# A decoder layer with an RG-LRU and dilated attention: rotated q and k and most of x transposed by DMA, six projection banks, and the convolution's first tap on ScalarE

## The chip, the cores and the metric

The kernel runs on the 8 cores of one Trainium2 chip. Each core computes one of the 8 sequences of the batch, with no traffic between cores. A core has a matrix engine (TensorE, PE in the profile), a vector engine (VectorE, DVE), a scalar engine (ScalarE, ACT), GpSimd (POOL) and an engine that only issues DMAs (SyncE, SP); each works through its own queue in order and waits on semaphores. The metric is the device time of the slowest core in microseconds; lower is better.

## The reference

Per sequence (2048 positions, 1024 channels, f32), with shift, scale and gate from a conditioning vector:

```python
h = rms_norm(x, norm_pre) * (1.0 + scale) + shift
xa, ga, q, k, v, gb = split(h @ w_in)              # six groups of 512 columns
xa = causal_depthwise_conv(xa, conv_w, conv_b)     # width 4
ya = rms_norm(rg_lru(xa, ...) * silu(ga))          # two block-diagonal gates, then h[t] = a[t] h[t-1] + u[t]
qh, kh = rotary(q) * 64 ** -0.5, rotary(k)         # 8 heads of 64
att = three windows (128, 1), (512, 4), (2048, 16) of causal attention, weighted by their denominators
yb = rms_norm(att * silu(gb))
x = x + gate * rms_norm(concat(ya, yb) @ w_out)
```

Matrix products take bf16 operands, except the two gates of the recurrence in f32.

## The kernel before

The work has four parts: a start that loads weights and forms shift and scale (to about 56 us), the projection stage, attention in 76 items (from about 311 us), and the output projection (from about 434 us). Everything about the change lies in the projection stage.

**Tiles.** x is read in blocks of 128 positions, four blocks to a tile. A block is normalised with positions on the partitions (`x_square`, `x_rstd`, `x_norm`; VectorE writes `xn`), and the projections need it with channels on the partitions: `x_transpose` makes 32 transposes of 128x128 on TensorE for a tile, into PSUM, and ScalarE (`hT_even`) and VectorE (`hT_odd`) each read half of them, multiply by the scale, add the shift and write `hT` in bf16.

**Slots.** The stage is written out by hand as 16 slots. Slot s projects 128 channels of xa and of ga over the 512 positions of tile s // 4 (`in_proj`), and some `fill` projections out of the table `FILL`: q and v in slots 0 to 7, k from slot 8, gb from slot 9. Beside it run, at a distance of slots, the convolution of slot s (`conv`, four taps on VectorE; `XC` holds two results), its two gates at the start of slot s + 1 (`gates`, TensorE), their tanh on ScalarE (`lru_gates`), the input of the recurrence in slot s + 2 (`lru_input`), the scan in slot s + 3 (`lru_scan`). Tile 1, 2 and 3 of x are normalised in slots 0, 2 and 4 (`XN_SLOT`) and transposed in slots 1, 3 and 5 (`XT_SLOT`).

**Banks.** Of the eight PSUM banks, 0 and 1 hold the gates, 2 to 5 take the projections in turn, and 6 and 7 take the transposes in turn. `turn` makes TensorE wait until the projection four before was read.

**q and k.** A block of q or k is a projection with positions on the partitions. VectorE rotates it out of PSUM (`rotary`: two products, then a sum into `QR`, a ring of two), TensorE transposes it with four 128x128 transposes (`qk_transpose`), and ScalarE copies the result into `QT` (positions sorted by their remainder of 16) or `KT` (`evac_qk`).

**Other queues.** SP issues x's loads as soon as the buffer before was normalised, then the gate's weights, and late the store of v to DRAM and its two loads back in other orders. GpSimd copies the last three columns of each convolution input (`tail`), and loads the projection weights.

Of the kernel before, what the change touches and what calls it, by code (L numbers as in the profile page):

```python
# [53 lines left out]
GN_SLOT = 12  # L54

# [3 lines left out]
PROJ = [(s, p) for s in range(NS) for p in range(2 + len(FILL[s]))]  # L59
# [3 lines left out]
def build_program():  # L63
# [15 lines left out]
    with contextlib.ExitStack() as st:  # L79
# [34 lines left out]
        o_wbd = alloc(1024)  # L114
# [9 lines left out]
        wbd = f32v(o_wbd, 1024).rearrange("p (g m) -> p g m", g=8)  # L124
# [30 lines left out]
        QR = [b16v(o_t + 3328 + i * 256, 512) for i in range(2)]  # L155
# [81 lines left out]

        def pbank(s, p):
            return bank(2 + PROJI[s, p] % 4)
# [16 lines left out]
        TR = [("x", 0, 0), ("x", 0, 1)]  # L256
        for s_ in range(NS + 1):
            if s_ in XT_SLOT:
                TR += [("x", XT_SLOT[s_], p) for p in range(4)]
            TR += [("qk", i) for i in before(s_)]  # L260
            if s_ == GN_SLOT:
                TR += [("gn", 0), ("gn", 1)]
            TR += [("qk", i) for i in here(s_)]
        TRI = {u: i for i, u in enumerate(TR)}
        TRI["x", 0, 2], TRI["x", 0, 3] = -6, -5

        def tr_bank(u):
            return 6 + TRI[u] % 2 if TRI[u] >= 0 else 6 + TRI[u]

        def transpose_read(u):  # L270

            if u[0] == "x":
                return [("v_hT" if u[2] % 2 else "a_hT", 4 * u[1] + 2 * (u[2] // 2) + 2)]
            if u[0] == "gn":
                return [("v_gnb", u[1] + 1)]
            return [("a_qk", u[1] + 1)]


# [55 lines left out]
        def _(sp):  # L334
# [66 lines left out]
        def _(pool):  # L401
# [928 lines left out]
```

## Time and profile before

| | |
|---|---|
| Median of 3 runs | 506.12 us (504.85 to 506.81) |
| Profiled execution | 504.4 us, span of its slowest core 502.9 us |
| Spans of the eight cores | 499.2 to 502.9 us |
| Busy: TensorE, VectorE, ScalarE, GpSimd | 387.4, 370.9, 354.6, 59.0 us |
| Projection stage | 68.9 (first gates) to 311.2 us |

The page is one profiled execution on the slowest core. The busy time of an engine says how much of the span it worked; what held the kernel at a place is read from who waited for whom there. A line such as L1105 is a line of the kernel as printed above.

### The profile page before, as it was taken

Reading aid. Unit: us, or ns where it says so; the run is one execution under the profiler, and the core shown is the slowest. Engines: PE = TensorE matmul, PEld = TensorE weight load, DVE = VectorE, ACT = ScalarE, POOL = GpSimd, SP = SyncE. Lnnn points to the kernel's source line nnn. Section 1 sums busy time; section 2 is a strip of 40 time slices with the busy share of each in tenths; the row PEclk is TensorE's granted clock in tenths of the full one; section 3 lists DMA queues with packets and bytes.
Section 4 is the critical chain, followed back from the end, with each engine's and each line's share of the span. In section 5 each row is a group of like instructions: output and inputs, shape, how many; then the busy total and the mean of one; then the engine's idle time right before and its main releaser. Section 6 shows DMA issues by size and latency. Waiting matters only on the chain.

```text
span 502.9 us, 10453 instructions; the slowest of 8 cores (499.2 to 502.9 us)
## 1 busy us (share of the span) xinstructions
PE 387.4 (77%) x3596; PEld 198.7 (40%) x3596; DVE 370.9 (74%) x513; ACT 354.6 (71%) x558; POOL 59.0 (12%) x76
## 2 busy tenths in 40 slices
PE   0024689959858995989979768778978888997994
PEld 0024334424323442334434323445555665543441
DVE  1586748486686878898889855689688897577776
ACT  3110578977978987586877797987778998755552
POOL 1022000000000010000000000024244544500000
PEclk9999999969979999799999999766789999998999
DMA  8999955050020256022180004400460000466796
GB/s 231 335 324 210 210 100 153 0 167 2 1 83 2 72 104 119 1 84 52 34 206 5 2 0 177 160 2 3 75 96 3 3 5 1 128 207 209 284 299 214
DMA packets 15779, 54.86 MB, mean 109 GB/s; under 512 B 1648, under 2 KB 3824, under 8 KB 14064
## 3 DMA queue, kind: packets, MB, share of 16 engines
q1 hardware_dynamic: 12960, 45.81, 29.1%
q0 software_dynamic: 2768, 8.39, 10.1%
q8 instruction: 30, 0.49, 0.4%
q14 instruction: 21, 0.17, 0.1%
HBM read 52.10 MB, written 10.49 MB: 124 GB/s over the span
## 4 chain that ended last, share of the span: by engine, by line
PE 32%; ACT 21%; DVE 19%; issue 13%; DMA 11%; SPq 1%; POOL 1%; DVEq 1%; ACTq 0%; POOLq 0%
DMA big<-x 11%; PE ps L700 9%; PE ps L536 6%; PE ps L517 4%; ACT big L900 4%; PE ps L657 3%; DVE big L1203 3%; PE ps L531 3%; DVE big L1109 3%; PE ps L628 2%; ACT L784 2%; DVE big L1139 2%; ACT big L720 2%; ACT big L784 1%; DVE big L1141 1%
## 5 line engine op out<-in xcount | busy, mean ns | idle before, releaser
L536 PE MATMUL ps<-big 128*128 128x512 bf16 x384 | 92.6, 392 | 8.8 <-DVE big L1141 8.8
L900 ACT ACTIVATE big<-ps 128x1024 bf16<-128x1024 f32 x76 | 75.0, 1028 | 10.1 <-PE ps L628 9.9
L1203 DVE TENSOR_TENSOR big<-big 128x1024 bf16<-128x1024 bf16 x76 | 63.2, 867 | 16.6 <-ACT big L900 16.4
L517 PE MATMUL ps<-big 128*128 128x512 bf16 x256 | 64.7, 408 | 8.1 <-ACT big L734 4.3
L657 PE MATMUL ps<-big 128*64 128x128 bf16 (+2 forms) x1136 | 59.1, 245 | 12.2 <-DVE big L1203 9.8
L700 PE MATMUL ps<-big 128*128 128x512 bf16 x256 | 57.6, 387 | 3.5 <-DVE big L1260 3.5
L536 PEld LDWEIGHTS ps<-big 128*128 128x128 bf16 x384 | 37.5, 100 | 55.2 <-issue 17.4
L628 PE MATMUL ps<-big 64*128 64x32 bf16 (+1 forms) x984 | 45.5, 225 | 7.8 <-ACT big L900 5.9
L517 PEld LDWEIGHTS ps<-big 128*128 128x128 bf16 x256 | 25.0, 103 | 52.6 <-issue 30.1
L628 PEld LDWEIGHTS ps<-big 64*128 64x128 bf16 x984 | 33.0, 137 | 30.7 <-issue 30.7
L493 PE MATMUL ps<-big 128*128 128x128 bf16 x128 | 11.9, 269 | 39.8 <-DVE big L1005 38.0
L657 PEld LDWEIGHTS ps<-big 128*64 128x64 bf16 x1136 | 32.4, 120 | 21.1 <-issue 17.3
L1087 DVE SCALAR_TENSOR_TENSOR big<-big 128x512 f32<-128x512 f32 x48 | 36.1, 751 | 5.7 <-DVE big L1087 0.5
L700 PEld LDWEIGHTS ps<-big 128*128 128x128 bf16 x256 | 25.2, 99 | 35.5 <-issue 6.9
L465 POOL TENSOR_TENSOR big<-big 128x512 f32<-128x512 f32 x16 | 26.4, 1651 | 80.8 <-DVE big L1215 80.8
L440 POOL COPY big<-big 128x3 f32<-128x3 f32 x16 | 3.4, 212 | 246.9 <-DVE big L1087 246.9
L531 PE MATMUL ps<-big 128*128 128x512 bf16 x128 | 29.8, 379 | 0.0
L720 ACT ACTIVATE big<-big 128x1024 bf16<-128x1024 f32 x16 | 16.7, 1049 | 16.3 <-DMA big<-x 16.3
L493 PEld LDWEIGHTS ps<-big 128*128 128x128 bf16 x128 | 10.5, 123 | 43.3 <-issue 43.3
L1145 DVE TENSOR_TENSOR big<-big 128x512 bf16<-128x512 f32 x32 | 22.2, 692 | 5.4 <-DVE big L1141 5.0
L1005 DVE TENSOR_SCALAR big<-big 128x1024 bf16<-128x1024 f32 x16 | 11.0, 749 | 18.7 <-ACT big L726 18.7
L1014 DVE SCALAR_TENSOR_TENSOR big<-big 128x2048 f32<-128x2048 f32 x7 | 16.5, 2351 | 10.1 <-DMA big<-w_ada 9.9
(120 smaller groups left out, 636.8 us busy)
## 6 DMA issues: line engine op xcount, KB each, us to landing
big<-x SPq DMA_DIRECT2D x32, 512.0 KB, 6.0
big<-w_ada SPq DMA_DIRECT2D x8, 1024.0 KB, 18.9
out<-big SPq DMA_DIRECT2D x15, 512.0 KB, 3.1
big<-w_att POOLq DMA_DIRECT2D x4, 1024.0 KB, 14.2
big<-w_ada SPq DMA_DIRECT2D x8, 512.0 KB, 4.7
big<-vscr SPq DMA_DIRECT2D x2, 2048.0 KB, 9.8
big<-w_lru POOLq DMA_DIRECT2D x8, 256.0 KB, 29.2
vscr<-big SPq DMA_DIRECT2D x1, 2048.0 KB, 13.4
```

The lines of the kernel that those rows point to most:

```text
L465: pool.tensor_tensor(out=YB4[j], in0=TN, in1=sgb[:, j, ch * 512:(ch + 1) * 512], op=ALU.mult).then_inc(sem("p_yb"), 1)
L493: ins = pe.transpose(out=pb[:, kk * 512 + b * 128:kk * 512 + (b + 1) * 128], in_=xn[b][:, (2 * p + kk) * 128:(2 * p + kk + 1) * 128], iden ...
L517: ins = pe.matmul(o, lhsT=WX[g][:, cj, kc, :], rhs=hT[:, kc, tc * 512:(tc + 1) * 512], start=(kc == 0), stop=(kc == 7))
L531: ins = pe.matmul(o, lhsT=W_[:, kc, cj * 128:(cj + 1) * 128], rhs=hT[:, kc, tc * 512:(tc + 1) * 512], start=(kc == 0), stop=(kc == 7))
L536: ins = pe.matmul(o, lhsT=hT[:, kc, i * 128:(i + 1) * 128], rhs=W_[:, kc, :], start=(kc == 0), stop=(kc == 7))
L628: ins = pe.matmul(bank(sb_ + a, lo, hi), lhsT=lh, rhs=rh, start=True, stop=True)
L657: ins = pe.matmul(of, lhsT=lh, rhs=rh, start=fresh[what, a], stop=False, skip_group_check=True)
L700: ins = pe.matmul(bank(b0 + h), lhsT=yT[:, ec, blk * 128:(blk + 1) * 128], rhs=woutb[:, ec, h * 512:(h + 1) * 512], start=(ec == 0), stop= ...
L720: act.activation(out=xn[b], in_=xs[b], func=AF.Square, accum_out=smc(SM_SS + 4 * tc + b)).then_inc(sem("a_ss"), 1)
L900: act.activation(out=Pt[pt], in_=view(ps[:, sb_ * 512:sb_ * 512 + 1], [[512, 2], [1, 512]]), func=AF.Exp, scale=0.125).then_inc(sem("a_e"), 1)
L1087: dve.scalar_tensor_tensor(out=C_, in0=X[:, 1 + k:513 + k], scalar=ppc(PP_CONVW + cj * 4 + k), in1=C_, op0=ALU.mult, op1=ALU.add).then_inc ...
L1203: dve.tensor_tensor(out=pv, in0=pv, in1=mview, op=ALU.mult).then_inc(sem("v_p"), 1)
```

## The change

1. x's tiles 1 to 3: as soon as a block of `xn` is written, SP issues a DMA that transposes it straight into `hT`; VectorE then modulates `hT` in place, eight instructions for a tile (`modulate`), in slots 1, 3 and 5 behind the convolution. TensorE transposes tile 0 alone.
2. q: SP writes each rotated block to a buffer in DRAM (`qscr`), its rows sorted, and when four are there transposes the 512 rows by one DMA into `QT`. k: SP transposes each block by DMA from `QR` into `KT`. `QR` is a ring of four. TensorE's `qk_transpose` and ScalarE's `evac_qk` go.
3. The projections of slots 0 to 13 take six banks in turn (2 to 7), those of 14 and 15 four.
4. The convolution's first tap with its bias is computed by ScalarE from PSUM (behind the plain copy `evac_xa`); VectorE keeps three taps.
5. SP's queue is written by slots: q and k out, the gate's weights, x's transposes each followed by the next load of x, the store of v in slot 8. The gate matrices are packed in half the space.

```diff
+V_SLOT = 8
-PROJ = [(s, p) for s in range(NS) for p in range(2 + len(FILL[s]))]
+PROJ = [(s, p) for s in range(NS) for p in list(range(2 + min(2, len(FILL[s])))) + (["gn0", "gn1"] if s == GN_SLOT else []) + list(range(4, 2 + len(FILL[s])))]
...
-            for t in range(4, NB):
+            for t in range(4, 8):
...
+            def qk_out(i):
+                kind, blk = QK[i]
+                c, u = blk // 4, blk % 4
+                sp.wait_ge(sem("v_qr"), i + 1)
+                if kind == "q":
+                    sp.dma_start(out=AP(qscr_d.tensor, (512 * c + 8 * u) * 512, [[512, 8], [32 * 512, 16], [1, 512]]), in_=QR[i % 4]).then_inc(sem("ld_qr%d" % (i % 4)), 16)
+                else:
+                    if blk == 0:
+                        sp.wait_ge(sem("ld_hT"), 192)
+                    sp.dma_start_transpose(out=KT[:, :, blk * 128:(blk + 1) * 128], in_=QR[i % 4]).then_inc(sem("ld_qr%d" % (i % 4)), 16)
+                if kind == "q" and u == 3:
+                    for n in range(i + 1):
+                        if QK[n][0] == "q" and QK[n][1] // 4 == c:
+                            sp.wait_ge(sem("ld_qr%d" % (n % 4)), 16 * (n // 4 + 1))
+                    sp.dma_start_transpose(out=QT[:, :, 512 * c:512 * (c + 1)], in_=qscr_d[512 * c:512 * (c + 1), :]).then_inc(sem("ld_qT"), 16)
+
+            def ld_gate(kc):
...
+            for s in range(NS):
+                for i in before(s) + here(s):
+                    qk_out(i)
+                for kc in GATE_PART.get(s, ()):
+                    ld_gate(kc + 2)
+                if s in XN_SLOT:
+                    tc = XN_SLOT[s]
+                    for b in range(4):
+                        sp.wait_ge(sem("v_xn"), 4 * tc + b + 1)
+                        sp.dma_start_transpose(out=hT[:, :, tc * 512 + b * 128:tc * 512 + (b + 1) * 128], in_=xn[b]).then_inc(sem("ld_hT"), 16)
+                        if tc < 3:
+                            ld_x(4 * tc + 4 + b)
+                        elif b == 3:
+                            for kc in range(2):
+                                ld_gate(kc)
+                if s == V_SLOT:
+                    sp.wait_ge(sem("a_v"), NB)
+                    sp.dma_start(out=vscr_d.rearrange("(b p) e -> p b e", p=128), in_=V1.rearrange("p b h m -> p b (h m)")).then_inc(sem("st_vscr"), 16)
...
+        BANKS, USED, turn_no = [], {}, {4: 0, 6: 0}
+        for n, (s_, p_) in enumerate(PROJ):
+            ring = 6 if s_ <= NS - 3 else 4
+            b_ = 2 + turn_no[ring] % ring
+            turn_no[ring] += 1
+            BANKS.append((b_, USED.get(b_, -1)))
+            USED[b_] = n
...
-                if n >= 4:
-                    name, v = projection_read(n - 4)
+                b, last = BANKS[n]
+                if last >= 0:
+                    name, v = projection_read(last)
                     pe.wait_ge(sem(name), v)
-                return bank(2 + n % 4)
...
+                return bank(b)
...
                     for p in range(2):
-                        if s in XT_SLOT:
-                            x_transpose(XT_SLOT[s], 2 * p)
-                            x_transpose(XT_SLOT[s], 2 * p + 1)
...
+                if s >= 2:
+                    act.wait_ge(sem("t_gate"), 2 * (s - 1))
+                    act.wait_ge(sem("v_u"), 2 * (s - 2) + 1)
+                cj = s % 4
+                act.activation(out=XC[s % 2], in_=pbank(s, 0), func=AF.Identity, scale=ppc(PP_CONVW + cj * 4 + 3), bias=ppc(PP_CONVB + cj)).then_inc(sem("a_xa"), 1)
...
+            def modulate(tc):
+                dve.wait_ge(sem("ld_hT"), 64 * tc)
+                for kc in range(8):
+                    h = hT[:, kc, tc * 512:(tc + 1) * 512]
+                    dve.tensor_scalar(out=h, in0=h, scalar1=smc(SM_G1 + kc), scalar2=smc(SM_SHIFT + kc), op0=ALU.mult, op1=ALU.add).then_inc(sem("v_hT"), 1)
...
-                dve.wait_ge(sem("a_xa"), s + 1)
-                if s >= 2:
-                    dve.wait_ge(sem("t_gate"), 2 * (s - 1))
-                    dve.wait_ge(sem("v_u"), 2 * (s - 2) + 1)
-                dve.tensor_scalar(out=C_, in0=X[:, 4:516], scalar1=ppc(PP_CONVW + cj * 4 + 3), scalar2=ppc(PP_CONVB + cj),
-                                  op0=ALU.mult, op1=ALU.add).then_inc(sem("v_conv"), 1)
+                dve.wait_ge(sem("a_xa"), 2 * s + 2)
                 for n, k in enumerate((2, 1, 0)):
-                    dve.wait_ge(sem("v_conv"), 4 * s + n + 1)
+                    if n:
...
-                if i >= 2:
-                    dve.wait_ge(sem("t_qT"), i - 1)
-                dve.tensor_tensor(out=QR[i % 2], in0=T1, in1=T2, op=ALU.add).then_inc(sem("v_qr"), 1)
+                if i >= 4:
+                    dve.wait_ge(sem("ld_qr%d" % (i % 4)), 16 * (i // 4))
+                dve.tensor_tensor(out=QR[i % 4], in0=T1, in1=T2, op=ALU.add).then_inc(sem("v_qr"), 1)
...
-                    hT_odd(XT_SLOT[s], (1,))
-                if s < NS:
-                    conv(s)
-                if s in XT_SLOT:
-                    hT_odd(XT_SLOT[s], (3,))
+                    modulate(XT_SLOT[s])
                 for i in here(s):
                     rotary(i)
```

TensorE, slots 2 and 3 of the kernel before (L562 gates, L517 the two recurrence projections, L536 the fills of q and v, L543 transposes of q, L493 transposes of x):

```order
L562 MATMUL ps<-big 64x512 x4
L517 MATMUL ps<-big 128x512 x16
L536 MATMUL ps<-big 128x512 x16
L543 MATMUL ps<-big 128x128 x4
L536 MATMUL ps<-big 128x512 x16
L543 MATMUL ps<-big 128x128 x4
L562 MATMUL ps<-big 64x512 x4
L517 MATMUL ps<-big 128x512 x16
L493 MATMUL ps<-big 128x128 x16
L536 MATMUL ps<-big 128x512 x8
L493 MATMUL ps<-big 128x128 x16
L536 MATMUL ps<-big 128x512 x8
```

and of the changed kernel, the same two slots (L573 gates, L534 recurrence projections, L553 fills):

```order
L573 MATMUL ps<-big 64x512 x4
L534 MATMUL ps<-big 128x512 x16
L553 MATMUL ps<-big 128x512 x32
L573 MATMUL ps<-big 64x512 x4
L534 MATMUL ps<-big 128x512 x16
```

The transposes are gone from TensorE's row, and with them their waits on VectorE and ScalarE.

SP before, behind the start's loads (L343 x's blocks, L362 the gate's weights, L365 its bias and norm rows, L368 the store of v):

```order
L343 DMA big<-x 128x1024 [waits v_xn] x12
L362 DMA big<-w_ada 128x1024 [waits v_xn]
L362 DMA big<-w_ada 128x1024
L362 DMA big<-w_ada 128x1024 [waits v_accg] x6
L365 DMA big<-rows 128x1024 [waits v_accg] x2
L368 DMA vscr<-big 128x16x512 [waits a_v]
```

and SP of the changed kernel up to the end of tile 2 (L354 q to DRAM, L382 transposes of x, L334 loads of x, L363 the transpose of 512 rows of q):

```order
L334 DMA big<-x 128x1024 [waits v_xn] x4
L354 DMA qscr<-big 8x16x512 [waits v_qr]
L382 DMA_TRANSPOSE big<-big 128x8x128 [waits v_xn]
L334 DMA big<-x 128x1024 [waits v_xn]
L382 DMA_TRANSPOSE big<-big 128x8x128 [waits v_xn]
...
L334 DMA big<-x 128x1024 [waits v_xn]
L354 DMA qscr<-big 8x16x512 [waits v_qr] x3
L363 DMA_TRANSPOSE big<-qscr 128x4x512 [waits ld_qr0,ld_qr1,ld_qr2,ld_qr3]
L354 DMA qscr<-big 8x16x512 [waits v_qr]
L382 DMA_TRANSPOSE big<-big 128x8x128 [waits v_xn]
L334 DMA big<-x 128x1024 [waits v_xn]
```

Where the twelve loads of x stood in a row, each now stands behind a transpose, and the blocks of q stand between the tiles.

VectorE in slot 3 before, from the sum of the rotary to the second half of `hT_odd` (L1145 the rotary's sum, L1095 and L1098 the recurrence's input, L1021 modulation out of PSUM, L1083 the first tap, L1087 the other taps):

```order
L1145 TENSOR_TENSOR big<-big 128x512 [waits v_rot,t_qT]
L1095 SCALAR_TENSOR_TENSOR big<-big 128x512 [waits a_tt,a_a2]
L1098 SCALAR_TENSOR_TENSOR big<-big 128x512 [waits v_a2,a_ri]
L1021 TENSOR_SCALAR big<-ps,big 128x512 [waits t_xT]
L1021 TENSOR_SCALAR big<-ps,big 128x512
L1083 TENSOR_SCALAR big<-big 128x512 [waits a_xa,t_gate,v_u]
L1087 SCALAR_TENSOR_TENSOR big<-big 128x512 [waits v_conv] x3
L1021 TENSOR_SCALAR big<-ps,big 128x512 [waits t_xT]
L1021 TENSOR_SCALAR big<-ps,big 128x512
```

and the same piece of the changed kernel (L1143, L1093, L1096, L1085 the three taps, L1016 modulation in place):

```order
L1143 TENSOR_TENSOR big<-big 128x512 [waits v_rot,ld_qr1]
L1093 SCALAR_TENSOR_TENSOR big<-big 128x512 [waits a_tt,a_a2]
L1096 SCALAR_TENSOR_TENSOR big<-big 128x512 [waits v_a2,a_ri]
L1085 SCALAR_TENSOR_TENSOR big<-big 128x512 [waits a_xa]
L1085 SCALAR_TENSOR_TENSOR big<-big 128x512 [waits v_conv] x2
L1016 TENSOR_SCALAR big<-big 128x512 [waits ld_hT]
L1016 TENSOR_SCALAR big<-big 128x512 x7
```

The first tap has left, its waits on the gates and on the recurrence's input (t_gate, v_u) are ScalarE's now, and all of the modulation stands behind the convolution and waits for the DMAs.

ScalarE in slot 3 of the changed kernel (L785 and L789 tanh of the gates, L763 the copy of xa, L768 the first tap, L822 a square, L774 SiLU of ga):

```order
L785 ACTIVATE big<-ps,big 128x512 [waits t_gate,v_y]
L789 ACTIVATE big<-ps,big 64x512 [waits t_gate]
L789 ACTIVATE big<-ps,big 64x512
L763 ACTIVATE big<-ps 128x512 [waits t_xa,p_xa0]
L768 ACTIVATE big<-ps,big 128x512 [waits t_gate,v_u]
L822 ACTIVATE big<-big 128x512 [waits v_y]
L774 ACTIVATE big<-ps 128x512 [waits t_ga,v_y]
```

L768 stands between the copy and the SiLU, with VectorE's v_u as its wait.

## Rows read from the trace of the kernel before

**Rows 1.** Busy time by stretch: start:end length, engines (x instructions), clock, DMA, GB/s.

```profile
85.60:97.60 12.00, 12.00 (x70) 5.41 (x68) 6.55 (x10) 11.88 (x21) 0.19 (x1) 1.00 0.00 0
97.60:120.80 23.20, 17.43 (x97) 8.70 (x96) 15.01 (x24) 17.15 (x26) 0.19 (x1) 0.78 0.31 91
...
135.10:156.75 21.65, 16.30 (x97) 7.74 (x96) 14.95 (x24) 17.07 (x26) 0.19 (x1) 0.84 0.14 48
...
218.70:238.20 19.50, 16.66 (x82) 7.13 (x81) 17.01 (x25) 13.31 (x20) 0.19 (x1) 0.91 0.19 53
238.20:252.20 14.00, 13.99 (x76) 6.27 (x76) 12.51 (x19) 12.58 (x19) 0.19 (x1) 1.00 0.14 40
...
sum 242.30, PE 205.08 PEld 90.60 DVE 187.74 ACT 197.39 POOL 4.38; mean PE 13.67 PEld 6.04 DVE 12.52 ACT 13.16 POOL 0.29
```

**Rows 2.** Waits from 78 to 312 us: total, times, longest.

```profile
DVE big L1105 <- ACT big L801: 11.7, 5, 4.3
...
DVE big L1005 <- ACT big L726: 11.0, 2, 6.2
...
PE ps L543 <- DVE big L1145: 8.9, 4, 3.7
PE ps L536 <- DVE big L1141: 8.8, 6, 2.7
...
DVE big L1083 <- ACT big L755: 7.3, 5, 2.1
```

**Rows 3.** Busy time of L493 (transposes of x), slots 1, 3 and 5.

```profile
sum 61.55, PE 8.31 PEld 7.17; mean PE 2.77 PEld 2.39
```

**Rows 4.** Lines by form: busy us, mean ns | idle before.

```profile
L734 ACT ACTIVATE big<-ps,big 128x512 bf16<-128x512 bf16 x16 | 11.5, 777 | 3.0 <-PE ps L493 3.0
...
L755 ACT ACTIVATE big<-ps 128x512 f32<-128x512 f32 x16 | 9.6, 597 | 1.7 <-PE ps L517 1.4
...
L843 ACT ACTIVATE big<-ps 128x512 bf16<-128x512 bf16 x16 | 9.3, 588 | 3.5 <-PE ps L543 3.5
...
L1083 DVE TENSOR_SCALAR big<-big 128x512 f32<-128x512 f32 x16 | 8.7, 544 | 9.2 <-ACT big L755 8.4
L1021 DVE TENSOR_SCALAR big<-ps,big 128x512 bf16<-128x512 bf16 x16 | 7.8, 536 | 0.2 <-DVE big L1064 0.2
```

**Rows 5.** Timeline of ScalarE in slot 3: start, us, line, [idle before].

```profile
110.19 0.60 ACT L755 ACTIVATE big<-ps 128x512 f32<-128x512 f32 x1
```

**Rows 6.** Timeline of VectorE, slots 0 to 5.

```profile
72.14 2.74 DVE L1005 TENSOR_SCALAR big<-big 128x1024 bf16<-128x1024 f32 x4 [6.29 <-ACT big L726]
...
78.33 2.46 DVE L1087 SCALAR_TENSOR_TENSOR big<-big 128x512 f32<-128x512 f32 x3
...
101.88 2.74 DVE L1005 TENSOR_SCALAR big<-big 128x1024 bf16<-128x1024 f32 x4 [6.25 <-ACT big L726]
...
110.81 0.69 DVE L1098 SCALAR_TENSOR_TENSOR big<-big 128x512 f32<-128x512 f32 x1 [0.18 <-DVE big L1095]
111.42 0.99 DVE L1021 TENSOR_SCALAR big<-ps,big 128x512 bf16<-128x512 bf16 x2
...
112.98 2.47 DVE L1087 SCALAR_TENSOR_TENSOR big<-big 128x512 f32<-128x512 f32 x3
...
139.27 2.74 DVE L1005 TENSOR_SCALAR big<-big 128x1024 bf16<-128x1024 f32 x4 [4.77 <-ACT big L726]
...
149.85 2.47 DVE L1087 SCALAR_TENSOR_TENSOR big<-big 128x512 f32<-128x512 f32 x3
```

**Rows 7.** DMA issues: count, KB each, median us from issue to landing.

```profile
big<-x SPq DMA_DIRECT2D x32, 512.0 KB, 6.0
...
big<-w_lru POOLq DMA_DIRECT2D x8, 256.0 KB, 29.2
vscr<-big SPq DMA_DIRECT2D x1, 2048.0 KB, 13.4
...
out<-big SPq DMA_DIRECT2D x2, 256.0 KB, 2.0
```

More of the change, by code:

```diff
@@ L154, in build_program @@
         RBC = f32v(o_t + 2816, 512)
-        QR = [b16v(o_t + 3328 + i * 256, 512) for i in range(2)]
+        QR = [b16v(o_t + 3328 + i * 256, 512) for i in range(2)] + [b16v(alloc(256), 512) for i in range(2)]
         A2 = [f32v(o_t + 3840 + i * 512, 512) for i in range(2)]
@@ L234, in here @@
             return [QKI[f] for f in FILL[s][:2] if f[0] in "qk"] if s < NS else []
+        BANKS, USED, turn_no = [], {}, {4: 0, 6: 0}
[5 more added lines that the diff above has]
+            USED[b_] = n
+        LAST67 = [max([n for n, (b_, u_) in enumerate(BANKS) if b_ == 6 + g], default=-1) for g in range(2)]
         def pbank(s, p):
-            return bank(2 + PROJI[s, p] % 4)
+            return bank(BANKS[PROJI[s, p]][0])
         def gate_bank(s, g):
@@ L254, in projection_read @@
             return "v_rot", 2 * QKI[kind, i] + 2
[L256 to L276, printed above, removed]
+        X_BANK = [6, 7, 0, 1]
         items = [(c, j, k) for c in range(4) for j in range(4) for k in range(5) if not (c == 0 and k == 3)]
@@ L580, in gate_sum @@
                 pe.wait_ge(sem("v_accg"), 8)
-                pe.matmul(bank(tr_turn(("gn", h))), lhsT=ones32, rhs=gn_bc[:, h * 512:(h + 1) * 512], start=True, stop=True).then_inc(sem("t_gn"), 1)
+                pe.matmul(turn(PROJI[GN_SLOT, "gn%d" % h]), lhsT=ones32, rhs=gn_bc[:, h * 512:(h + 1) * 512], start=True, stop=True).then_inc(sem("t_gn"), 1)
             pe.wait_ge(sem("v_const"), 1)
             for p in range(4):
-                x_transpose(0, p)
+                x_transpose(p)
             ada_columns()
@@ L600, in _ @@
                     gates(s)
-                for i in before(s):
-                    qk_transpose(i)
                 if s == GN_SLOT:
@@ L610, in _ @@
                         lru_ss((s - 6) // 4, 0)
-                    for i in here(s):
-                        qk_transpose(i)
             def scores(i):
@@ L671, in att_ss @@
                 ins.then_inc(sem("t_ssb"), 1)
-            pe.wait_ge(sem("a_qk"), len(QK))
+            pe.wait_ge(sem("ld_qT"), 64)
+            for i in range(4):
+                pe.wait_ge(sem("ld_qr%d" % i), 16 * len(QK) // 4)
             pe.wait_ge(sem("v_gnb"), 2)
@@ L767, in lru_gates @@
                 if s == NS - 1:
-                    act.wait_ge(sem("t_qT"), len(QK))
+                    for i in range(2):
+                        act.wait_ge(sem("ld_qr%d" % i), 16 * len(QK) // 4)
                 elif s >= 2:
@@ L866, in _ @@
                 for p in range(2):
-                    if s in XT_SLOT:
-                        hT_even(XT_SLOT[s], (2 * p,))
                     evac_v(s, (p,))
                     silu_gb(s, (p,))
-                for i in before(s):
-                    evac_qk(i)
                 if s < NS - 1:
@@ L884, in _ @@
                         lru_rstd((s - 6) // 4, 0)
-                for i in here(s):
-                    evac_qk(i)
             act.wait_ge(sem("v_qr"), len(QK))
```

99 lines of the change are left out of this document (40 added, 59 removed).

## The prediction, made before the changed kernel ran

> **What bounds the kernel now.** I read the pieces by slot first, then the waits, the lines by form, the timeline of VectorE, and the DMA issues. The change touches the projection stage only, from the first projections to the start of attention (68.9 to 311.2 us here, 16 slots); what comes before and behind it issues the same instructions, and I carry its time over. In that stage no engine is full: of 242.3 us TensorE is busy 205.1, ScalarE 197.4, VectorE 187.7 [rows 1]. They wait for each other in a ring: projection, evacuation, convolution, gates, recurrence. Two kinds of slot stand out. Slots 3 and 5, in which x's next 512 positions are transposed, last 23.2 and 21.65 us against 12.0 of slot 2, at a granted clock of 0.78 and 0.84 [rows 1]. From slot 8 on, with three blocks of k in a slot, VectorE is nearly full: 17.0 of 19.5 us in slot 10 [rows 1]. So a microsecond taken from TensorE or ScalarE is worth something only where VectorE waited for it, and I make the sum on VectorE. Its large waits inside 78 to 312 us are for ScalarE: 11.7 us before the recurrence (L1105), 11.0 before x's normalisation (L1005), 7.3 before the convolution (L1083) [rows 2].
>
> **TensorE and the banks.** 96 transposes of x go; they take 8.3 us [rows 3]. The 128 of q and k go too, and with them the waits in their place, 8.9 us behind the rotary's last instruction (L1145); the wait for a projection bank that rotary had not read yet, 8.8 us (L1141) [rows 2], is what six banks instead of four can shorten. None of it is on VectorE's own queue. Where VectorE is the fuller engine, TensorE will wait for the convolution instead. I book nothing here but a part of the clock: in slots 3 and 5 a clock of 0.78 and 0.84 over 17.43 and 16.30 us of busy time is 3.8 + 2.6 = 6.4 us of lengthened work [rows 1]. The waits that came before it (for the normalised x, for a rotary) shrink by some part; I take a third, **-2.0**, between 0 and -6.4.
>
> **The first tap.** VectorE loses 16 instructions of 544 ns [rows 4] with 0.1 us to the next one, 16 x 0.64 = 10.3 us. But the tap writes the buffer that the input of the recurrence two slots back (L1098) still reads, and L1098 stands right in front of the convolution on VectorE. Before, order on one engine settled that; now ScalarE waits for L1098 and VectorE then waits for ScalarE. In slot 3 the evacuation ended at 110.19 + 0.60 = 110.79 [rows 5] and L1098 at 110.81 + 0.69 = 111.50 [rows 6]; it is the first of 9 slots with this order (3 to 6, 8, 10 to 13). There VectorE stands still for a tap (as long as L755's evacuation out of PSUM, 597 ns [rows 4], ends between that and L734's 777) and two handovers of 0.1: 0.8 us each, 7.2. In the other 7 slots VectorE is already waiting for the evacuation, and the tap behind it adds 0.6 each, 4.2. Together 11.4 against 10.3: **+1.1**, between -1 and +4. ScalarE stands still there as well, longest where VectorE has most to do, and has what stands behind it (the SiLU of the gate branch, the evacuations, the decay) moved later. Six banks are the cover for that; without them TensorE would stop too.
>
> **x by DMA, and the modulation.** 12 readings of PSUM at 536 ns, 0.47 apart, go from VectorE (5.6 us), and 24 in-place passes over SBUF come [rows 4]. No row has this form. The nearest, L1083, also has two per-partition scalars, at 544 for f32 out of SBUF, and L1021 has 536 for bf16 out of PSUM; the two widths of element cost the same in them, so I take something below, 0.34 us apart, 8.2 us; ends: 0.15 (3.6) and 0.47 (11.3). **+2.6**, between -2.0 and +5.7.
>
> The modulation now waits in VectorE's queue for the last of four DMA transposes, and rotary, convolution and all that hangs on them are queued behind it. Room for it is from the end of the first x normalisation to the end of the convolution, less 1.5 us that leave from between (0.99 of two PSUM readings, 0.5 of the tap and its gap): slot 1 from 72.9 to 79.3, slot 3 from 102.6 to 113.9, slot 5 from 140.0 to 150.8, that is 6.4, 11.3 and 10.8 us [rows 6]. The trace of before has no DMA transpose. Rows for 256 KB, which is one block of x: 2.0 us from issue to landing for a store at the end, 29.2 for a weight load in the crowded start; 512 KB of x: 6.0 [rows 7]. I take 3 us for a landing, nearest to the first, and one block each 2.2 us since on SP's queue, in tiles 1 and 2, a load of x stands between two of them: 6.6 + 3 = 9.6 us from the first block. That is 3.2 us too late in slot 1, in time in slots 3 and 5: **+3.2**. Ends: 0 (all hidden), and with 29.2 us a block about 110 us in each of three slots.
>
> **q and k.** A q block now goes to DRAM and comes back as 512 transposed columns; a k block is transposed from SBUF. Nobody on TensorE needs them before attention. VectorE's rotary waits only for the DMA four blocks back, against two in the old ring. In slots 8 to 12 three blocks come each 14 to 19.5 us [rows 1], so a k transfer may take some 5 us each before anyone waits. On SP's queue they stand between gate-weight loads and the 2 MB store of v, 13.4 us to landing [rows 7], now in slot 8; the k block behind it has a ring of four, some 18 us. Booked at nothing; if a k transfer took 8 us, three a slot would need 24 and cost some 7 us a slot.
>
> **ScalarE's relief.** It loses 12 modulations (two in 1.45 us, 8.7 us) and 32 evacuations of q and k of some 588 ns (18.8), and gains 16 taps (9.6) [rows 4]: 18 us less over the stage. Of VectorE's waits for it, the 11.7 before the recurrence [rows 2] is where this arrives, since decay and square root stand behind what is removed, with some waits for the tanh; I take **-8.5**, between -4 and -13. The 11.0 before x's normalisation stays, as it is four squares and two small activations, all kept. When these waits go, VectorE's own work is what is next.
>
> **The sum.** -2.0 + 1.1 + 2.6 + 3.2 - 8.5 = -3.6 us. The profiled execution took 504.4 us with a span of 502.9, so 500.8 for such a one; against the median of the runs, 506.12, it is **502.5 us**. Half a per cent, 2.5 us, is about what a measurement of this kernel can tell from no change.
>
> **Rivals.**
> - *Later transposes, slower than before.* A block each 3.3 us or more, so that the fourth lands 16 us behind the first instead of 9.6: stalls of 9.6, 4.7 and 5.2 us, 19.5 instead of 3.2, so 502.5 + 16.3 = **519 us**. For it: SP's queue is in order, with a load of 512 KB between two blocks at 6.0 us to landing [rows 7]. Against it: the DMA engines are nearly idle in these slots (53 GB/s in slot 10, 0 in slot 2 [rows 1]). It decides, that is makes the kernel slower by over 0.5%, when the fourth lands later than 12.6 us (6.2 + 1.3 + 1.8 = 9.3 us of stall, 6.1 more than booked).
> - *Much later.* Ten microseconds a block, inside the two rows for 256 KB: stalls of 33.6, 28.7 and 29.2 us, so 91.5 - 3.2 = 88 more, **591 us**. Nothing in the trace speaks for it but the crowded row.
> The Trainium skill ("VectorE: DVE Perf Modes", The three transpose paths) gives 1309 ns for one 128x128 square by DMA against 390 on TensorE; eight squares one after the other would be an estimated 10.5 us a block. No row here shows a DMA transpose.
> - *Nothing arrives.* The tap's handover costs its upper end and the modulation hers (+2.9 + 3.1), or ScalarE's stops eat half of the relief: **506 us**. For it: VectorE is full from slot 8 on.
> - *All hidden.* No stall (-3.2) and two thirds of the clock instead of one (-2.3): **497 us**. For it: TensorE's stops in slots 3 and 5 hang on the steps that leave.
>
> **How the numbers follow.** Forecast 0.42, with an own range of 498 to 507 (of it faster 0.32, same 0.08, slower 0.02); later transposes 0.22; much later 0.07; nothing arrives 0.16 (same 0.13, slower 0.03); all hidden 0.13. Faster by over 0.5%: 0.32 + 0.13 = 0.45; within: 0.08 + 0.13 = 0.21; slower: 0.02 + 0.22 + 0.07 + 0.03 = 0.34. The range is 495 to 523: it leaves out the 0.07, the upper part of the later transposes, and a little below.
>
> **What the profile after would show.** Right: slots 1, 3 and 5 shorter by 2 to 5 us each; VectorE's wait before the convolution about twice the 7.3 us and in most slots 0.7 to 0.9 long; its wait before the recurrence below 5; ScalarE waiting for VectorE before the tap, 20 us and more in total; TensorE waiting for the convolution; slots 8 to 13 no shorter than now. Wrong: a wait for a DMA before the modulation over 3 us in slots 3 or 5, a rotary's last instruction waiting for a DMA, the in-place pass above 0.47 us, or a projection stage that is over 8 us shorter, in which case VectorE wasn't what held it.

## The result, and the profile after

The changed kernel takes 508.7 us (median of 6 runs, five of them between 507.55 and 509.01) against 505.8 for the kernel before on the same chip: ratio 1.0055, 95% interval 1.0035 to 1.0076. A second measurement gave 1.0047 (1.0030 to 1.0065). It is slower by half a per cent, where the forecast was 502.5 us, faster by 0.7%. The time is inside the range that was given; the sign is the wrong one. In some runs, whatever the kernel, one half of the chip works at a lower clock (519.4 us here); medians count such runs, ratios and intervals leave them out.

The profiled execution took 508.6 us with a span of 507.1, on core 0. The projection stage runs from 69.0 to 315.9 us: 246.9 us against 242.3, 4.6 longer, and what lies ahead of and behind it is 260.2 us against 260.6. So all of the difference is in the stage. This is its busy time by slots (start:end, length, then busy time of TensorE, its weight loads, VectorE, ScalarE and GpSimd with the instructions, granted clock, DMA share, GB/s); the rows are slots 1, 2, 3, 5, 8 and 10, and the sum over all:

```profile
69.00:80.50 11.50, 11.50 (x57) 4.83 (x56) 6.89 (x10) 11.19 (x18) 0.19 (x1) 1.00 0.58 125
80.50:100.10 19.60, 13.95 (x57) 5.28 (x56) 11.42 (x22) 9.54 (x16) 0.19 (x1) 0.83 0.61 144
100.10:120.65 20.55, 14.24 (x57) 5.36 (x57) 11.41 (x17) 15.71 (x25) 0.18 (x1) 0.83 0.59 130
...
136.90:157.50 20.60, 15.92 (x57) 5.61 (x58) 13.02 (x22) 16.27 (x26) 0.24 (x1) 0.76 0.53 129
...
189.50:202.35 12.85, 9.96 (x50) 3.97 (x49) 10.73 (x17) 8.34 (x12) 0.71 (x2) 1.00 0.90 190
...
216.80:239.80 23.00, 16.00 (x70) 6.42 (x70) 20.34 (x29) 14.84 (x22) 0.19 (x1) 0.93 0.25 68
...
sum 246.90, PE 197.26 PEld 77.23 DVE 181.97 ACT 183.10 POOL 4.29; mean PE 13.15 PEld 5.15 DVE 12.13 ACT 12.21 POOL 0.29
```

Every engine has less to do than in [rows 1]: TensorE 7.8 us, VectorE 5.8, ScalarE 14.3. Yet the stage is longer, so the waits grew. Slot 2 went from 12.0 to 19.6 us and its clock from 1.00 to 0.83; slot 3 is 2.7 shorter and slot 5 only 1.1. The slots are cut at TensorE's gates; VectorE can be behind, and its work of slot 1 runs on into the second row here. Two rows of the kernel before that [rows 1] leaves out, slots 1 and 8:

```profile
68.90:85.60 16.70, 14.20 (x98) 7.00 (x96) 12.54 (x21) 14.81 (x24) 0.19 (x1) 1.00 0.45 133
...
185.10:202.80 17.70, 11.51 (x66) 4.95 (x64) 15.74 (x24) 12.07 (x17) 0.19 (x1) 0.94 0.61 120
```

These are the waits of the three engines from 66 to 312 us (who <- whom: us in total, times, longest):

```profile
DVE big L1001 <- ACT big L734: 18.5, 3, 6.6
DVE big L1085 <- ACT big L768: 17.8, 15, 2.3
DVE big L1016 <- DMA big<-big: 8.2, 2, 6.7
...
DVE big L1103 <- ACT big L815: 3.7, 1, 3.7
...
ACT big L768 <- DVE big L1096: 30.4, 11, 9.9
ACT big L785 <- DVE big L1116: 26.3, 11, 4.7
...
PE ps L553 <- DVE big L1139: 18.4, 6, 6.1
...
PE ps L573 <- DVE big L1085: 10.2, 4, 4.0
PE ps L548 <- DVE big L1139: 6.1, 2, 4.9
```

L1001 is x's normalisation (L1005 before), L1085 the convolution's remaining taps, L768 the first tap on ScalarE, L1016 the modulation in place, L1103 the recurrence's step that was L1105, L1096 the input of the recurrence (L1098 before). L785 is the first tanh of the gates, L1116 writes the recurrence's result, L1139 is the rotary's second product, L548 the fills of gb. Against [rows 2] the wait before the recurrence fell from 11.7 to 3.7 and the one before the convolution rose from 7.3 to 17.8. New are 8.2 us for a DMA (5.5 to 6.9 on the seven other cores) and 30.4 us in which ScalarE stands before the tap.

How one of these leads to the next is seen in slots 1 and 2. First SP's queue (start, us of issue), in which L382 transposes a block of x and L334 loads one:

```profile
73.31 1.33 SPq L382 DMA_TRANSPOSE big<-big  x1
74.75 0.52 SPq L334 DMA_DIRECT2D big<-x  x1
75.36 1.24 SPq L382 DMA_TRANSPOSE big<-big  x1
76.70 0.53 SPq L334 DMA_DIRECT2D big<-x  x1
77.32 2.29 SPq L382 DMA_TRANSPOSE big<-big  x1
79.70 0.53 SPq L334 DMA_DIRECT2D big<-x  x1
80.32 1.58 SPq L382 DMA_TRANSPOSE big<-big  x1
```

Then VectorE and, behind the dots, ScalarE:

```profile
77.67 2.46 DVE L1085 SCALAR_TENSOR_TENSOR big<-big 128x512 f32<-128x512 f32 x3 [0.45 <-ACT big L768]
86.81 2.67 DVE L1016 TENSOR_SCALAR big<-big 128x512 bf16<-128x512 bf16 x8 [6.68 <-DMA big<-big]
...
94.45 0.69 DVE L1096 SCALAR_TENSOR_TENSOR big<-big 128x512 f32<-128x512 f32 x1 [0.18 <-DVE big L1093]
96.13 2.47 DVE L1085 SCALAR_TENSOR_TENSOR big<-big 128x512 f32<-128x512 f32 x3 [0.98 <-ACT big L768]
...
84.78 0.60 ACT L763 ACTIVATE big<-ps 128x512 f32<-128x512 f32 x1
95.24 0.78 ACT L768 ACTIVATE big<-ps,big 128x512 f32<-128x512 f32 x1 [9.86 <-DVE big L1096]
95.91 1.04 ACT L728 ACTIVATE big<-big 128x1024 bf16<-128x1024 f32 x1
```

VectorE is done with the convolution at 80.13 and waits 6.68 us for the fourth block. Eight modulations, two rotaries and L1093 follow, and only L1096 at 94.45 lets ScalarE run its tap. ScalarE had been ready since 85.38. Behind the tap stand x's squares (L728). They write `xn` and need the last transpose of it to have landed, which was so at 86.8; they began at 95.91, 9 us later, for the tap's sake. The tap itself waited so long because the modulation stood ahead of L1096: here one cost feeds the other.

### The profile page after: what moved, and what is told of

Read it like the earlier page. It is cut to its first block, busy times and chain, and to the rows that moved or that the text cites. A ratio compares the mean times of both kernels' runs of the same rounds, so it can differ in the third digit from the quotient of the medians.

```text
span 507.1 us, 9937 instructions; the slowest of 8 cores (501.8 to 507.1 us)
## 1 busy us (share of the span) xinstructions
PE 379.1 (75%) x3372; PEld 184.7 (36%) x3372; DVE 365.1 (72%) x509; ACT 340.7 (67%) x530; POOL 57.8 (11%) x76
## 2 busy tenths in 40 slices
DMA packets 47649, 64.01 MB, mean 126 GB/s; under 512 B 31472, under 2 KB 35696, under 8 KB 45936
## 4 chain that ended last, share of the span: by engine, by line
DVE 27%; PE 24%; ACT 18%; issue 16%; DMA 9%; SPq 4%; POOL 1%; DVEq 1%; ACTq 0%; POOLq 0%
PE ps L706 9%; DMA big<-w_ada 6%; ACT big L896 5%; PE ps L534 5%; DVE big L1137 3%; DVE big L1139 3%; DMA big<-big 3%; DVE big L1198 2%; DVE big L1085 2%; DVE big L1107 2%; PE ps L661 2%; PE ps L553 2%; ACT big L728 2%; PE ps L548 2%; SPq L382 2%
## 5 line engine op out<-in xcount | busy, mean ns | idle before, releaser
L553 PE MATMUL ps<-big 128*128 128x512 bf16 x384 | 95.3, 404 | 20.5 <-DVE big L1139 18.4
L534 PE MATMUL ps<-big 128*128 128x512 bf16 x256 | 65.6, 415 | 4.3 <-ACT big L742 4.3
L553 PEld LDWEIGHTS ps<-big 128*128 128x128 bf16 x384 | 38.8, 103 | 75.0 <-issue 37.0
L706 PE MATMUL ps<-big 128*128 128x512 bf16 x256 | 57.6, 387 | 3.4 <-DVE big L1255 3.4
L1085 DVE SCALAR_TENSOR_TENSOR big<-big 128x512 f32<-128x512 f32 x48 | 36.1, 752 | 23.1 <-ACT big L768 19.6
L534 PEld LDWEIGHTS ps<-big 128*128 128x128 bf16 x256 | 25.5, 105 | 51.0 <-issue 29.1
L706 PEld LDWEIGHTS ps<-big 128*128 128x128 bf16 x256 | 25.3, 100 | 35.3 <-issue 6.9
L548 PE MATMUL ps<-big 128*128 128x512 bf16 x128 | 30.9, 390 | 7.3 <-DVE big L1139 6.1
L573 PE MATMUL ps<-big 64*64 64x512 f32 x128 | 19.9, 692 | 21.2 <-ACT big L828 10.6
L768 ACT ACTIVATE big<-ps,big 128x512 f32<-128x512 f32 x16 | 12.4, 776 | 30.4 <-DVE big L1096 30.4
L785 ACT ACTIVATE big<-ps,big 128x512 f32<-128x512 f32 x16 | 11.0, 685 | 26.3 <-DVE big L1116 26.3
L728 ACT ACTIVATE big<-big 128x1024 bf16<-128x1024 f32 x16 | 16.7, 1048 | 16.6 <-DMA big<-x 16.6
L510 PE MATMUL ps<-big 128*128 128x128 bf16 x32 | 3.6, 310 | 31.6 <-DVE big L1001 31.6
L1143 DVE TENSOR_TENSOR big<-big 128x512 bf16<-128x512 f32 x32 | 22.2, 693 | 6.0 <-DVE big L1139 5.6
```

Source lines behind the costliest of these rows:

```text
L534: ins = pe.matmul(o, lhsT=WX[g][:, cj, kc, :], rhs=hT[:, kc, tc * 512:(tc + 1) * 512], start=(kc == 0), stop=(kc == 7))
L548: ins = pe.matmul(o, lhsT=W_[:, kc, cj * 128:(cj + 1) * 128], rhs=hT[:, kc, tc * 512:(tc + 1) * 512], start=(kc == 0), stop=(kc == 7))
L553: ins = pe.matmul(o, lhsT=hT[:, kc, i * 128:(i + 1) * 128], rhs=W_[:, kc, :], start=(kc == 0), stop=(kc == 7))
L706: ins = pe.matmul(bank(b0 + h), lhsT=yT[:, ec, blk * 128:(blk + 1) * 128], rhs=woutb[:, ec, h * 512:(h + 1) * 512], start=(ec == 0), stop= ...
L728: act.activation(out=xn[b], in_=xs[b], func=AF.Square, accum_out=smc(SM_SS + 4 * tc + b)).then_inc(sem("a_ss"), 1)
L1085: dve.scalar_tensor_tensor(out=C_, in0=X[:, 1 + k:513 + k], scalar=ppc(PP_CONVW + cj * 4 + k), in1=C_, op0=ALU.mult, op1=ALU.add).then_inc ...
```

## The experiments

Ratios are of each kernel to the kernel before on the same chip, with their 95% intervals (three chips in all, on which the kernel before took 506.9, 504.8 and 506.1 us); the changed kernel's is 1.0055 (1.0035 to 1.0076). In the expectations H stands for the handover of the tap (ScalarE waits for VectorE, VectorE for ScalarE) as the cause, D for the DMA transposes that land late, and W, with the third buffer, for what is set against H there and would leave the time above 503 us.

**The tap back on VectorE, all else as changed.**

```diff
-                if s >= 2:
-                    act.wait_ge(sem("t_gate"), 2 * (s - 1))
-                    act.wait_ge(sem("v_u"), 2 * (s - 2) + 1)
-                act.activation(out=XC[s % 2], in_=pbank(s, 0), func=AF.Identity, scale=..., bias=...).then_inc(sem("a_xa"), 1)
...
+                dve.tensor_scalar(out=C_, in0=X[:, 4:516], scalar1=..., scalar2=..., op0=ALU.mult, op1=ALU.add).then_inc(sem("v_conv"), 1)
```

> The changed kernel with the first tap back on VectorE (16 instructions of 0.54 us more there, 16 of 0.78 less on ScalarE). Theory H, the handover: the tap on ScalarE makes ScalarE stop for the recurrence's input (30.4 us of waits) and VectorE for the tap (19.6 us), so undoing it saves 6 to 10 us against the changed kernel: about 500 us, faster than before by some 1%. Theory D, late DMAs: only the wait for the transposes matters (8.2 us); this kernel keeps it and stays within 2 us of the changed one, 507 to 510 us. Theory C, the clock and TensorE's longer stops: nothing changes, 508 us.

Measured: 497.05 us, 0.9796 (0.9773 to 0.9819), 2.6% below the changed kernel and more than H had (6 to 10 us). The stage is 233.6 us, 13.3 less, although VectorE is busy 189.9 us in it instead of 182.0. Its waits, from 66 to 312 us:

```profile
DVE big L996 <- ACT big L734: 12.4, 3, 6.3
...
DVE big L1011 <- DMA big<-big: 6.8, 2, 5.9
...
DVE big L1080 <- ACT big L763: 4.8, 3, 1.6
...
DVE big L1102 <- ACT big L810: 2.9, 1, 2.9
```

The wait before the convolution is 13.0 us shorter, and the one before x's normalisation (L996) 6.1: without the tap ScalarE goes from the evacuation straight to the squares of x, held only by the transposes, as its timeline in slot 2 shows.

```profile
83.02 0.60 ACT L763 ACTIVATE big<-ps 128x512 f32<-128x512 f32 x1
85.10 1.06 ACT L728 ACTIVATE big<-big 128x1024 bf16<-128x1024 f32 x1 [1.48 <-DMA big<-big]
```

**The tap alone, put into the kernel before.** The same edit the other way round.

> The kernel before with one part of the change alone: the first tap on ScalarE. Theory H: slower than before by 6 to 10 us (512 to 516 us), with VectorE's wait before the convolution at some 20 us and ScalarE's for the recurrence's input at some 10 to 20. As predicted before the result (+1.1 us, between -1 and +4): 506 to 508 us. Theory C: as before, 506 us.

Measured: 516.66 us, 1.0191 (1.0174 to 1.0208): 9.8 us slower by itself, stage 252.9. VectorE has 7.5 us less to do there and waits 18.1 more. Its waits from 66 to 312 us:

```profile
DVE big L1010 <- ACT big L726: 19.5, 3, 7.0
DVE big L1106 <- ACT big L806: 15.5, 6, 5.3
DVE big L1088 <- ACT big L760: 15.1, 11, 2.6
...
DVE big L1026 <- PE ps L493: 3.9, 3, 1.9
```

(L1010 is x's normalisation, L1106 the recurrence, L1088 the convolution, L1026 the modulation out of PSUM.) Before the convolution it waits 15.1 us against 7.3: 7.8 more, which is about what it no longer computes. That exchange is nearly even, as forecast. What costs is the rest: the wait before the recurrence is 3.8 longer, before x's normalisation about 2, and 3.9 us for the transposes of x are new. All of these wait for ScalarE, in whose queue the tap now stands, or for TensorE; that the tap is what delays them is read from the order of the queues, not from a row.

**A third buffer, so that ScalarE need not wait.** `XC` gets a third tile in slots 0 to 11, out of a place that is free until then; the tap stays on ScalarE.

```diff
-                    act.wait_ge(sem("v_u"), 2 * (s - 2) + 1)
+                    act.wait_ge(sem("v_u"), 2 * XCP[s] + 1)
...
-                act.activation(out=XC[s % 2], in_=pbank(s, 0), ...)
+                act.activation(out=XCB[XCI[s]], in_=pbank(s, 0), ...)
```

`XCI` is s modulo 3 up to slot 11; `XCP` is the slot that used the buffer last.

> The changed kernel, first tap on ScalarE as there, with three buffers for the convolution's result in slots 0 to 11 (two from slot 12), so that the tap need not wait for the recurrence's input two slots back. Theory H (the wait costs, not the work of 0.78 us on ScalarE): the 30.4 us of ScalarE's waits before the tap fall below 10, VectorE's 19.6 us before the convolution below 10, and the time to 493 to 498 us, at least as fast as with the tap back on VectorE (497). Theory W (the work itself on ScalarE costs): it stays above 503 us.

Measured: 492.34 us, 0.9758 (0.9726 to 0.9789). It is the wait that costs: with the tap's 777 ns still on ScalarE the kernel is 3.0% faster than the changed one. Against the tap back on VectorE (0.9796) the two intervals overlap, so these two kernels are not told apart. No wait of ScalarE before the tap is left in its list, and VectorE's before the convolution is 6.9 us:

```profile
ACT big L789 <- DVE big L1120: 26.4, 10, 4.9
...
DVE big L1089 <- ACT big L772: 6.9, 4, 2.1
```

(Both from 66 to 312 us. L789 is the tanh, L1089 the convolution, L772 the tap.)

**The four transposes of a tile first, then its four loads.**

```diff
-                        if tc < 3:
-                            ld_x(4 * tc + 4 + b)
+                        if tc < 3 and b == 3:
+                            for b2 in range(4):
+                                ld_x(4 * tc + 4 + b2)
```

> The changed kernel with the four transposes of a tile issued in a row on SP's queue and the four loads of x behind them, instead of in turn. Theory D: the fourth block lands some 4 us earlier, VectorE's wait before the modulation falls from 8.2 us to under 4, and the time by 4 to 7 us, to 502 to 505 us. Theory H: at most 2 us. If the loads between them don't delay the transposes, the wait stays at 8 us and the time at 508 us.

Measured: 502.88 us, 0.9913 (0.9898 to 0.9928), stage 239.95. SP's queue and VectorE in slot 1:

```profile
74.26 5.50 SPq L382 DMA_TRANSPOSE big<-big  x4
79.85 2.51 SPq L334 DMA_DIRECT2D big<-x  x4
...
78.62 2.46 DVE L1086 SCALAR_TENSOR_TENSOR big<-big 128x512 f32<-128x512 f32 x3 [0.46 <-ACT big L769]
82.24 2.67 DVE L1017 TENSOR_SCALAR big<-big 128x512 bf16<-128x512 bf16 x8 [1.16 <-DMA big<-big]
```

The first issue and the modulation are 8.0 us apart, against 13.5 in the changed kernel. VectorE's wait for the DMA is 1.2 us in total instead of 8.2, and the time fell by 1.4%, 7.2 us, about the 7.0 of that wait on the slowest core. ScalarE's stop before the tap fell with it, from 30.4 to 24.8 us, the longest from 9.9 to 4.3.

**q and k by DMA alone, in the kernel before** (with `QR` as a ring of four and SP's queue by slots; four banks, x and the tap as before).

> The kernel before with q and k alone transposed by DMA (ring of four for the rotated blocks, the store of v in slot 8, gate matrices packed; x and its banks, four projection banks and the first tap as before). It frees TensorE of 128 transposes and the 8.9 us of waits in front of them, and ScalarE of 32 evacuations. If the relief of ScalarE is worth the 8.5 us that I booked: 498 to 501 us. If the relief is small because VectorE is full from slot 8 on: 504 to 506 us. If the DMAs of k hold up the ring: slower than 506 us, with a wait of the rotary for a DMA.

Measured: 501.05 us, 0.9888 (0.9874 to 0.9903): a gain of 5.7 us. The wait before the recurrence is 9.6 us in 4 stops against 11.7, and that before x's normalisation 16.3 against 17.3 (both from 66 to 312 us). No rotary waits for a DMA.

```profile
DVE big L1030 <- ACT big L754: 16.3, 3, 6.3
DVE big L1130 <- ACT big L830: 9.6, 4, 3.1
```

**x's tiles 1 to 3 by DMA alone, in the kernel before** (with the modulation in place and the loads between the transposes).

> The kernel before with x's tiles 1 to 3 alone transposed by DMA (each block's transpose followed by the next load of x) and modulated in place by VectorE; q and k, the first tap and four projection banks as before. Theory D, late DMAs: VectorE waits 8 to 13 us for the blocks in slots 1, 3 and 5, more than TensorE's transposes cost there, and the kernel is slower than before by 3 to 8 us (509 to 514 us). If the landing is hidden, the 8.3 us of transposes and the half clock behind their waits come back: 500 to 504 us.

Measured: 512.2 us, 1.0106 (1.0075 to 1.0138): 5.4 us slower. VectorE waits 5.6 us for the DMA, 5.3 of them at once, where 8 to 13 was expected. Its wait before the recurrence (L1114) is 5.8 us against 11.7, in a kernel that is slower:

```profile
DVE big L1114 <- ACT big L804: 5.8, 4, 2.9
DVE big L1031 <- DMA big<-big: 5.6, 2, 5.3
```

**Four banks instead of six.** `ring = 4` for all slots, in the changed kernel. It was measured twice, the second time beside the changed kernel.

> The changed kernel with four projection banks in turn instead of six. If VectorE and ScalarE hold the projection stage and TensorE only follows: within 2 us of the changed kernel (507 to 511 us). If six banks are the cover for ScalarE's stops, as I wrote: slower by 4 us or more (513 us and up), with longer waits of TensorE for a bank.

> The changed kernel itself, run again beside the next three so that they can be set against it on one chip. Its ratio to the kernel before was 1.0055 (1.0035 to 1.0076). All theories: 507 to 510 us, ratio 1.003 to 1.009.

> The changed kernel with a ring of four projection banks instead of six, a second time, since the first (1.0101 against 1.0055) settled nothing. If six banks are the cover that the prediction named, TensorE stops where ScalarE stands before the tap and the time is 3 us or more above the changed kernel beside it (ratio 1.011 or more). If VectorE's own queue holds the end, TensorE may stop longer but the time is within 2 us of it (1.002 to 1.009).

Measured first: 511.94 us, 1.0101 (1.0059 to 1.0144), from runs between 506.6 and 512.5 us. Then, side by side: six banks 508.88 us, 1.0047 (1.0030 to 1.0065); four banks 509.04, 1.0052 (1.0030 to 1.0073). By the pair on one chip the two banks are worth nothing; the first run alone, between its two expectations, would give them some 2.5 us. Without them TensorE waits more for the rotary (L1139) and less for other things; its waits from 66 to 312 us add up to 50.7 us with four banks and 49.6 with six:

```profile
PE ps L553 <- DVE big L1139: 23.4, 10, 7.5
PE ps L534 <- DVE big L1139: 12.1, 4, 5.5
...
ACT big L768 <- DVE big L1096: 18.8, 11, 3.1
```

That is 35.5 us in the first two rows, where the changed kernel beside it had 18.6 and none. But ScalarE then stands before the tap for 18.8 us instead of 30.8 there. My reading, which no run separates: the two banks let TensorE and ScalarE run ahead to a place where ScalarE stands anyway.

**Four banks, with the tap back on VectorE.**

> The changed kernel with two edits: first tap back on VectorE, and a ring of four banks. If the six banks are worth something of their own, apart from the tap, this is 2 us or more slower than the tap back with six (497.05, ratio 0.9796): ratio 0.984 or more. If they matter only where ScalarE stands before the tap, it is within 2 us of it: 0.976 to 0.983.

Measured: 503.43 us, 0.9954 (0.9935 to 0.9973), against 0.9796 with six, on another chip. So the two banks are worth 1.6%, 8 us, once the tap does not hold ScalarE, and nothing while it does. Read the other way, the tap on ScalarE costs 1.0%, 5 us, with four banks and 2.6% with six. The case in which the banks matter of their own had this sign, at a threshold of 0.984; it came out much larger.

**The corrections together.** The tap back with the transposes first, and the third buffer with the transposes first.

> The changed kernel with two edits: first tap back on VectorE, and the four transposes of a tile of x issued in a row ahead of the four loads. If the two costs are apart (the tap's handover 11 us, the late landing about 7), they add up: 0.9796 x 0.9913 / 1.0055 = 0.966, that is 487 to 491 us, and the wait for a DMA before the modulation goes from 6.8 to about 1 us. If the late landing was in part hidden by the handover, or the other way round, less comes: 492 to 495.

> The kernel of the three buffers with, besides, the four transposes of a tile issued in a row and the loads of x behind them. If the two waits are separate costs they add up: 4 to 7 us below the kernel with three buffers, 487 to 493 us. If one had hidden the other: no more than 2 us below it.

Measured: 492.15 us, 0.9729 (0.9696 to 0.9761), and 487.52 us, 0.9640 (0.9621 to 0.9659). With the tap on VectorE the new order on SP's queue gave 3.4 us (across two chips), not the 7 that the sum of the two costs asked for; the wait for the DMA went from 6.8 us to 0.9, while that before x's normalisation rose from 12.4 to 14.5. With the third buffer it gave 6.0, and that kernel is the fastest of all, 3.6% faster than before. Its stage is 224.9 us at the clock of before:

```profile
69.10:294.01 224.91, 191.75 (x865) 76.63 (x864) 181.06 (x278) 182.10 (x266) 4.34 (x17) 0.94 0.46 108
```

The three edits of the change and the banks, in per cent of the kernel before:

| (chips differ between rows and columns) | first tap on ScalarE, two buffers | first tap on VectorE | first tap on ScalarE, three buffers |
|---|---|---|---|
| kernel before | +1.9 | 0 | not run |
| all of the change, four banks | +0.5 (first run +1.0) | -0.5 | not run |
| all of the change, six banks | +0.5 | -2.0 | -2.4 |
| the same, transposes first | -0.9 | -2.7 | -3.6 |

## Why the prediction was wrong

The sum was made on VectorE, and its terms can be read there. VectorE is busy 5.8 us less in the stage and idle 10.4 more.

- **The late landing, booked +3.2: this step failed and turned the sign.** It measured +8.2, 6.68 in slot 1 and 1.57 in slot 3. I had taken a block each 2.2 us and 3 us for the landing, 9.6 us for the fourth. The issues came 2.05, 1.96 and 3.00 us apart, so the spacing was nearly right, and the third took 2.29 us of SP's time; the landing was not, 3.0 to 6.9 us, median 4.3, and 6.5 for the fourth block of slot 1. The modulation began 13.5 us behind the first issue. In a row, without loads between, they land in 3.1 to 3.7. The 5.0 us above the booking are more than the sum's -3.6. The forecast did name this as a rival, with the loads between as the cause, at 0.22 and 519 us; of its stalls of 9.6, 4.7 and 5.2 came 6.7, 1.6 and 0. Its argument against the rival, DMA engines nearly idle "in these slots", took its figures from slots 10 and 2. In the slots of the transposes, 1, 3 and 5, they had moved 133, 91 and 48 GB/s before. With the transposes first the sum's sign holds: 502.9 us.
- **The first tap, booked +1.1: this step failed, by what it left out.** The direct exchange was as booked: the wait before the convolution rose by 10.5 us where 10.3 of work and gaps left. But taking the tap back saves 2.6% or 13 us (13.3 in the stage; 5 with four banks), and adding it alone costs 9.8. Undoing either this or the late landing alone makes the kernel faster than before (0.9796 and 0.9913). I saw that ScalarE would stand and that its later work would move, and priced that at nothing, since six banks were to cover it. With the tap on ScalarE they cover nothing, six measuring like four: a bank lets TensorE run ahead, but the squares of x, the tanh and the decay are in ScalarE's own queue, behind the tap. In slot 2 the squares began 9 us after they could have. ScalarE stood before the tap in 11 slots, where 9 were forecast.
- **The clock, booked -2.0: failed.** The mean clock of the stage went from 0.94 to 0.92, with 0.83, 0.83 and 0.76 in slots 2, 3 and 5. In slot 2 TensorE stops behind the rotary that stood behind the modulation:

```profile
90.83 9.36 PE L553 MATMUL ps<-big 128*128 128x512 bf16 x32 [5.65 <-DVE big L1139]
```

  The banks had no term of their own beside this one. They are worth 8 us without the tap on ScalarE, and nothing with it.
- **The wait before x's normalisation, "stays": wrong, though it looks right.** From 78 us on it is 12.2 us against 11.0. With the tap back it is 6.1 (12.4 less the 6.3 of the first), though with four banks it is 9.8. Where it hung on ScalarE's place in its queue, and not on the length of the squares, it could shrink.
- **ScalarE's relief, booked -8.5: the size matches, the cause is not shown.** The wait before the recurrence fell by 8.0, and ScalarE has 14.3 us less to do, not 18: a tap takes 777 ns, where about 600 was priced. q and k alone made the kernel 5.7 us faster, with 2.1 us less of that wait. x's tiles alone took 5.9 us off the wait, and that kernel was 5.4 us slower. So most of the fall came with an edit that cost time. VectorE stands 5.3 us for the DMA there, and may only come later to what it would have waited for; how much of the 8.0 is relief and how much is such lateness stays open.
- **The modulation, booked +2.6: right.** Eight in 2.67 us are 0.33 apart (0.34 was taken): 8.0 us against 5.6 that left, +2.4.
- **q and k at nothing: right.** No rotary's last instruction waits for a DMA in any run.

These terms as measured (landing +8.2, tap +0.2, clock 0 because VectorE has no row for it, normalisation +1.2, relief -8.0, modulation +2.4) make +4.0, and the stage is 4.6 longer; 0.6 is left without a name. So the ledger from before to after nearly closes. Yet it would put the tap at +0.2, and the experiments say 5 to 13, by the banks and the kernel around it. A ledger between two profiles prices an edit by what became worse. The waits that would have become shorter without it stand in no row.

The rival "much later" fell with [rows 7]'s crowded 29.2 us: issued in a row, blocks came 1.37 us apart on SP's queue and landed 3.3 us after issue (median), 191 GB/s for 256 KB each 1.37 us. The Trainium skill ("VectorE: DVE Perf Modes", The three transpose paths) gives 1309 ns for one square of 128x128, by which eight one after the other would be an estimated 10.5 us a block; the trace disagrees with that sum. The Trainium skill ("DMA: Bandwidth & Descriptors", Latency and other measured facts) gives 261 GB/s for a transposing DMA with a non-contiguous middle dimension, an estimated 1.0 us for 256 KB, which is nearer to the 1.37.

"Nothing arrives", 506 us, was the nearest in time. By its own terms, +2.9 and +3.1, it would have been 508.5 us, and half of the relief lost 506.7. The tap's handover and the modulation did not come to their upper ends; that ScalarE's stops cost is what the experiments show, though not in the row that it named.

Of the signs promised: slot 1 is 5.2 us shorter, slot 3 2.7, slot 5 only 1.1; the wait before the recurrence is below 5 and ScalarE's before the tap is over 20, as said; TensorE does wait for the convolution (10.2 us). The wait before the convolution is 17.8, two and a half times the old one, 1.2 us each and not 0.7 to 0.9. A wait for a DMA over 3 us came in slot 1, not in slots 3 or 5. Slots 8 to 13 were to be no shorter; they took 96.2 us against 99.0, with slot 8 4.9 shorter and slot 10 3.5 longer.

Not tried: to keep two buffers and put the tap behind the squares and the gates in ScalarE's queue.

## What to carry to other kernels

When an instruction goes to another engine's queue with a wait in front of it, price all that stands behind it in that queue, not just the two engines' exchange; if a third buffer takes the wait away, the harm can go with it (here +0.5% became -2.4%, as good as the move undone). More buffers at one stage can be worth nothing while a handover elsewhere holds an engine, and much once it is gone (here the banks, 0 and 8 us). In a DMA queue, put what someone waits for ahead of the prefetches; here that gave 3.4 to 7 us and cost nothing that a run showed. And when two waits feed each other, as the late blocks and the tap did here, price them together.

## What the runs showed of the hardware

- A DMA transpose of 256 KB in bf16 (128x1024, SBUF to SBUF) takes SP 1.23 to 1.35 us to issue and lands in 3.1 to 3.7 us in a row; with loads of 512 KB between them the issue went up to 2.29 us and the landing to 6.9.
- With 28 transposes out of SBUF, 4 out of DRAM and 16 stores of q, the kernel's DMA packets went from 15,779 to 47,649, of which 31,472 are under 512 bytes, and the DMA share of the stage from 0.24 to 0.41.
- A multiply and add with two per-partition scalars in place over 128x512 of bf16 in SBUF takes VectorE 411 ns, against 544 for f32 [rows 4]. On ScalarE an Identity with scale and bias out of PSUM into f32 takes 777 ns where a copy takes 597:

```profile
L1016 DVE TENSOR_SCALAR big<-big x24: 405/411/420, 86.8 to 158.9; 128x512 bf16<-128x512 bf16 x24
L768 ACT ACTIVATE big<-ps,big x16: 772/777/778, 60.1 to 309.0; 128x512 f32<-128x512 f32 x16
```

(Minimum, median and maximum in ns, first and last start in us.)
